# Expert weights of a pair loaded as one 4 MB transfer instead of two of 2 MB

**Trace summary.** How to read it: one execution, slowest core, us unless ns; L and a number is a source line. 1 busy time by engine, 2 the same in 40 slices (tenths; PEclk the granted TensorE clock), 3 DMA queues, 4 the chain that set the end, 5 groups by cost and what they waited for, 6 DMA issues and landing times. The chain is left out here.

```text
span 2047.3 us, 28212 instructions
## 1 busy us (share of the span) xinstructions
PE 1773.3 (87%) x11242; PEld 976.4 (48%) x11242; DVE 612.4 (30%) x1555; ACT 318.9 (16%) x710; POOL 176.2 (9%) x276
## 2 busy tenths in 40 slices
PE   6998877888699999999879987778876999999996
PEld 3555555665344443444345555556553443344343
DVE  3035466545111101110030345675441101110112
ACT  1111233213010000000021213331131000000001
POOL 0002021120100000000000030222010000000000
PEclk8999878998799999999989998899978999999998
DMA  8553000014889999999876520000249999999996
GB/s 320 209 226 123 32 1 1 17 37 170 355 345 429 426 426 428 426 427 427 373 278 233 206 99 16 2 2 17 102 177 378 390 427 426 428 426 426 428 426 260
DMA packets 51362, 529.47 MB, mean 259 GB/s; under 512 B 5952, under 2 KB 8000, under 8 KB 16192
## 3 DMA queue, kind: packets, MB, share of 16 engines
q1 hardware_dynamic: 45648, 513.50, 60.8%
q10 hardware_dynamic: 3888, 8.33, 1.1%
q0 software_dynamic: 1728, 6.29, 0.8%
HBM read 513.42 MB, written 14.68 MB: 258 GB/s over the span
## 5 line engine op out<-in xcount | busy, mean ns | idle before, releaser
L1617 PE MATMUL bank<-arena 128*64 128x512 f32 x2048 | 468.1, 611 | 46.7 <-DMA arena<-in_exp_w 42.0
L1617 PEld LDWEIGHTS bank<-arena 128*64 128x64 f32 x2048 | 162.2, 140 | 345.2 <-issue 345.1
L491 PE MATMUL bank<-arena 128*128 128x385 f32 x704 | 241.1, 500 | 3.5 <-ACT arena L932 3.5
L1650 PE MATMUL bank<-arena 128*64 128x512 f32 x1024 | 231.0, 604 | 0.5 <-DVE arena L1735 0.5
L1733 DVE TENSOR_TENSOR arena<-arena,bank 128x512 f32<-128x512 f32 x32 | 22.0, 687 | 584.8 <-ACT arena L1758 584.8
L893 POOL TENSOR_TENSOR arena<-arena,const 128x256 f32<-128x256 f32 x168 | 123.3, 758 | 695.9 <-DVE arena L1237 563.2
L1624 PE MATMUL bank<-arena 128*128 128x384 f32 (+2 forms) x768 | 180.0, 385 | 1.4 <-ACT arena L1762 1.4
L491 PEld LDWEIGHTS bank<-arena 128*128 128x128 f32 x704 | 134.9, 195 | 95.0 <-issue 9.8
L1624 PEld LDWEIGHTS bank<-arena 128*128 128x128 f32 x768 | 121.1, 191 | 57.8 <-issue 24.3
L1650 PEld LDWEIGHTS bank<-arena 128*64 128x64 f32 x1024 | 71.5, 138 | 137.6 <-issue 137.6
L1797 POOL COPY arena<-arena 128x512 f32 x60 | 36.8, 614 | 841.7 <-PE bank L1617 700.1
(11 more groups left out here) (279 smaller groups left out, 1753.4 us busy)
## 6 DMA issues: line engine op xcount, KB each, us to landing
arena<-in_exp_w SPq DMA_DIRECT2D x200, 2048.0 KB, 16.7
arena<-in_w_mod SPq DMA_DIRECT2D x48, 1024.0 KB, 5.4
arena<-in_w_in SPq DMA_DIRECT2D x22, 1024.0 KB, 8.4
xrows<-arena SPq DMA_DIRECT2D x24, 256.0 KB, 3.6
arena<-in_w_out SPq DMA_DIRECT2D x8, 768.0 KB, 4.3
arena<-xrows ACTq DMA_DIRECT2D x12, 512.0 KB, 15.0
const<-in_const SPq DMA_DIRECT2D x1, 2245.5 KB, 11.1
arena<-in_w_rest SPq DMA_DIRECT2D x2, 1024.0 KB, 4.9
```

Of the source, the lines that this page charges most:

```text
L491: last = mm(b[:, 0:W - 2], w[:, c, j * P:(j + 1) * P], hT[:, c, 1:W - 1], start=(c == 0), stop=(c == KC - 1))
L1617: last = mm(b[HALF[j], :], Xg[:, c, j, :], unit[2 * m + j][:, c * DE:(c + 1) * DE], start=(c == 0), stop=(c == KC - 1))
L1650: last = mm(b[HALF[j], :], hidT[:, f_, j, :], unit[4 + j][:, lo:lo + 512], start=(f_ == 0), stop=(f_ == FC - 1))
```

**Starting point.**

| what | value |
|---|---|
| median of 3 runs | 2051.27 us (2047.51 to 2052.2) |
| the profiled execution's own time | 2049.11 us |
| its span | 2047.3 us |
| TensorE (PE) busy | 1773.3 us, 87% |
| weight loads into TensorE (PEld) busy | 976.4 us, 48% |
| VectorE (DVE) busy | 612.4 us, 30% |
| ScalarE (ACT) busy | 318.9 us, 16% |
| transfers, all queues | 51362 packets, 529.47 MB |
| loads of expert weights | 200 of 2048 KB, median 16.7 us from issue to landing |
| TensorE's idle time ahead of an up product until expert weights landed | 42.0 us, 24 times |

**Reference program.**

```python
def grouped_expert_mlp(xf, e_idx, e_w, w1, w3, w2):   # cut: the sorting of tokens into blocks
    ...
    def expert_block(args):
        x_blk, e = args
        hid = jax.nn.silu(x_blk @ w1[e]) * (x_blk @ w3[e])
        return hid @ w2[e]
    yb = lax.map(expert_block, (xb, block_exp)).reshape(n_slots, d)
    y = jnp.zeros((n_tok + 1, d), xf.dtype).at[slot_tok].add(yb * slot_w[:, None])
    return y[:n_tok]
# w1, w3: 32 x 1024 x 512 per layer; w2: 32 x 512 x 1024 per layer
```

**Patch.** The host lays the weights of the two experts of a pair side by side, so that one row of the HBM tensor holds 32 KB: 16 KB of the first expert and then 16 KB of the second. Two neighbouring buffers become one destination (`both`), of 32 KB in each partition. Each pair of 2 MB loads becomes one of 4 MB, with one semaphore in place of two. The moments of issue, what each load waits for, and the products stay as they are.

```diff
         unit = [arena[:, m_at + i * 4096:m_at + (i + 1) * 4096] for i in range(6)]
+        both = [arena[:, m_at + m * 8192:m_at + (m + 1) * 8192] for m in range(3)]
...
                     for m, name in ((1, "exp_w3"), (0, "exp_w1")):
-                        for j in range(2):
-                            sp.dma_start(unit[2 * m + j], a[name][bass.ds((layer * N_EXP + j) * P, P), :])\
-                              .then_inc(sem("first_loaded"), 16)
+                        sp.dma_start(both[m], a[name][bass.ds(layer * (N_EXP // 2) * P, P), :])\
+                          .then_inc(sem("first_loaded"), 16)
...
-                    def load(i, m, j):
-                        src = a[("exp_w1", "exp_w3", "exp_w2")[m]][bass.ds((layer * N_EXP + i * 2 + j) * P, P), :]
-                        sp.dma_start(unit[2 * m + j], src).then_inc(sem(f"unit{2 * m + j}"), 16)
+                    def load(i, m):
+                        src = a[("exp_w1", "exp_w3", "exp_w2")[m]][bass.ds((layer * PAIRS + i) * P, P), :]
+                        sp.dma_start(both[m], src).then_inc(sem(f"both{m}"), 16)
...
                     with sp.Fori(1, PAIRS) as i:
                         full_b(sp, i - 1, B_UP)
-                        for j in range(2):
-                            load(i, 1, j)
+                        load(i, 1)
                         full_a(sp, i - 1, A_UP)
-                        for j in range(2):
-                            load(i, 0, j)
+                        load(i, 0)
                         full_a(sp, i - 1, A_DOWN)
-                        for j in range(2):
-                            load(i, 2, j)
+                        load(i, 2)
...
-                            for j in range(2):
-                                loaded(i, m, j)
+                            loaded(i, m)
                             for c in range(KC):
                                 for j in range(2):
                                     last = mm(b[HALF[j], :], Xg[:, c, j, :], unit[2 * m + j][:, c * DE:(c + 1) * DE],
...
+    def by_pairs(x):
+
+        return x.reshape(L * N_EXP // 2, 2, P, -1).transpose(0, 2, 1, 3).reshape(L * N_EXP // 2 * P, -1)
...
-        "exp_w1": pieces(i["exp_w1"].reshape(L * N_EXP, D, DE), DE),
-        "exp_w3": pieces(i["exp_w3"].reshape(L * N_EXP, D, DE), DE),
-        "exp_w2": pieces(i["exp_w2"].reshape(L * N_EXP, DE, D), D),
+        "exp_w1": by_pairs(pieces(i["exp_w1"].reshape(L * N_EXP, D, DE), DE)),
+        "exp_w3": by_pairs(pieces(i["exp_w3"].reshape(L * N_EXP, D, DE), DE)),
+        "exp_w2": by_pairs(pieces(i["exp_w2"].reshape(L * N_EXP, DE, D), D)),
```

More of the change, by code:

```diff
@@ L861, in _ @@
                     sp.wait_ge(sem("rows_cleared"), 16 * 2 * ROW_TILES)
-                    sp.wait_ge(sem("first_loaded"), 64)
+                    sp.wait_ge(sem("first_loaded"), 32)
                 @block.gpsimd
@@ L1536, in _ @@
                 def _(sp):
-                    def load(i, m, j):
-                        src = a[("exp_w1", "exp_w3", "exp_w2")[m]][bass.ds((layer * N_EXP + i * 2 + j) * P, P), :]
-                        sp.dma_start(unit[2 * m + j], src).then_inc(sem(f"unit{2 * m + j}"), 16)
-                    for j in range(2):
-                        load(0, 2, j)
+                    def load(i, m):
+                        src = a[("exp_w1", "exp_w3", "exp_w2")[m]][bass.ds((layer * PAIRS + i) * P, P), :]
+                        sp.dma_start(both[m], src).then_inc(sem(f"both{m}"), 16)
+                    load(0, 2)
                     with sp.Fori(1, PAIRS) as i:
                         full_b(sp, i - 1, B_UP)
-                        for j in range(2):
-                            load(i, 1, j)
+                        load(i, 1)
                         full_a(sp, i - 1, A_UP)
-                        for j in range(2):
-                            load(i, 0, j)
+                        load(i, 0)
                         full_a(sp, i - 1, A_DOWN)
-                        for j in range(2):
-                            load(i, 2, j)
+                        load(i, 2)
                     full_b(sp, LAST, B_UP)
-                    for j in range(2):
-                        load(0, 1, j)
+                    load(0, 1)
                     full_a(sp, LAST, A_UP)
[L1558 to L1561, removed]
+                    load(0, 0)
+                    for m in range(2):
+                        sp.wait_ge(sem(f"both{m}"), 16 * PAIRS)
                 @block.tensor
@@ L1591, in all_rows, with loaded @@
                         pe.wait_ge(sem("xd_b_emptied"), ROW_TILES + 1)
-                    def loaded(i, m, j):
+                    def loaded(i, m):
                         if m == 2:
-                            pe.wait_ge(sem(f"unit{2 * m + j}"), i * 16 + 16)
+                            pe.wait_ge(sem(f"both{m}"), i * 16 + 16)
                         elif not (isinstance(i, int) and i == 0):
-                            pe.wait_ge(sem(f"unit{2 * m + j}"), i * 16)
+                            pe.wait_ge(sem(f"both{m}"), i * 16)
                     def up(i):
@@ L1640, in down @@
                     def down(i):
-                        for j in range(2):
-                            loaded(i, 2, j)
+                        loaded(i, 2)
                         emptied_b(pe, i, B_HT)
```

**Effect.** New time over old: 1.0059, so slower.

The kernel with 4 MB transfers takes 2062.19 us (median of six runs, 2058.77 to 2065.3) against 2050.61 us for the kernel before on the same chip: a ratio of 1.0059, 95% interval 1.0046 to 1.0072. The change costs about 12 us. The profiled execution was the fastest of the six: 2058.77 us, with a span of 2057.0 us against 2047.3 us before. In the lines that follow an up product is L1610, a down product L1642 and the scatter L1617.

The account below looks back on a forecast made before the run. The prediction took the weight transfers to bound the expert sweep, some 30 pairs at 29.5 us, about 890 us. Longer rows would save 0.1 to 0.3% of that, 1 to 3 us, giving 2049 us, range 2036 to 2062 us.

Parts of the forecast that it names:

- no clear change as the likeliest case: Whole kernel: time within 0.2% of the kernel before, chance 0.48; faster by over 0.2% had 0.30, slower 0.22.
- Only the rate of the stream, or a gap in it, can move this stage.: Expert sweep: weight transfers set the pace, 29.5 us per pair, some 30 pairs about 890 us of the span.
- The same bytes at the same moments; TensorE waited for both halves already.: Weight loads in the sweep: same bytes, moments and buffers, so the merged semaphore makes nothing start earlier or later.
- The gain of a longer row, 1 to 3 us.: Weight stream in the sweep: doubling rows again brings 0.1 to 0.3% of 890 us, less than the previous doubling.
- The way to a slower kernel that was named: Weight stream: 32 KB rows about 1% slower, 0.3 us per pair, 9 us over 30 pairs; slower kernel's chance 0.22.

**Why the prediction was wrong.**

The forecast was 2049 us, between 2036 and 2062 us, with no clear change as the likeliest case; measured were 2062.19 us against 2050.61 us, 0.59% slower by the ratio of the runs.

**The main cause.** The longer weight packets delay the row stores at the start of each expert sweep, and the first pair waits for them. There GpSimd stores the tokens' 768 rows of 4 KB, ordered by expert, and ScalarE waits for the last of them before the first pair's activation. TensorE's wait for that pair's result went from 25.7 us to 50.4 us over the two layers, 24.7 us more, while the rest of the sweeps gained 8.5 us. With only three of each layer's 48 weight loads put back to rows of 16 KB, in two transfers of 2 MB each and in the new host layout, the wait was 28.6 us, close to the 25.7 us before, and the kernel took 2039.63 us, 0.39% less than the kernel before (2047.07 us beside it). That shows the place, and that the layout is not the cause. With rows of 16 KB throughout, in the old layout and still one transfer of 4 MB, the wait was 29.3 us and the kernel took 2046.51 us, as before: so the size of the transfer is not the cause either. What the two runs have in common is the shorter packet.

**"Only the rate of the stream, or a gap in it, can move this stage."** The prediction took the whole expert sweep as paced by the weight transfers. This step failed. It holds from about the fourth pair on: the first two distances between scatters, the additions to the token sums of which there is one for each pair, were 26.94 to 27.06 us in both kernels, and only the later ones fell with the faster stream, from 29.5 to 29.2 us. The step was drawn from windows inside the sweep, and the first pair has another limit: the landing of the last of 768 rows of 4 KB, which ScalarE awaits before its first activation. The list of waits of the kernel before held the sign, 25.7 us in two waits of up to 12.9 us on VectorE, each longer than any single wait for weights (2.3 us at most).

**"The same bytes at the same moments; TensorE waited for both halves already."** True of the weights, but not of the transfers beside them. What a longer packet costs a transfer on another queue was put at nothing, without a reason; it measured 12.4 us per layer. Per layer the wait was 8.0 us with the three loads in packets of 8 KB, 12.9 us with 16 KB at 0.615 us each, and 25.2 us with 32 KB at 1.218 us. From 16 to 32 KB that is about 20 us for each microsecond of packet, as if some 20 weight packets went ahead of the last rows; this is an estimate from two points. Loads of 32 KB rows into 64 partitions, with packets of 2.57 us, gave 50.8 us, but there 430 of the 768 rows started only as the whole weight stream ended, so that point does not test the estimate. The Trainium skill, in "DMA: Bandwidth & Descriptors", section "Queues, rings and completion order", says that each engine takes its queues in turn and switches only between packets. The counts of packets agree with that rule: while both kinds were queued, 338 row packets started beside 299 weight packets with the loads into 64 partitions, and 535 beside 544 with the 8 KB packets while the rows were brought back. The records do not name the engine of a packet, so the turns on one engine were not seen themselves, and why the last rows are few and late (53 after the first 12 us, 24 before) stays open.

**The gain of a longer row, 1 to 3 us.** The direction was right and the size too small. A packet of 32 KB took 1.218 us against twice 0.615 us, the stream went from 427 to 432 GB/s, and the sweeps gained 8.5 us. The prediction compared rows of 8 KB and 16 KB and concluded that another doubling brings less. That comparison rested on short bursts early in the kernel, in slices of 1.1 us that alternate between 422 and 430 GB/s, which is too coarse to exclude 1%. By the medians of the packet records the second doubling brought more: 0.309 us for 8 KB, 0.615 for 16 KB (0.5% below twice as much) and 1.218 for 32 KB (1.0% below).

**The way to a slower kernel that was named**, rows of 32 KB streaming 1% slower and ending at 2060 us, gave nearly the measured time for a reason that did not occur. The stream was about 1% faster, so the near agreement is luck.

**What to carry to other kernels.**

In this kernel a larger packet on the bulk queue delayed the small transfers on another queue: packets of 1.218 us in place of 0.615 us made the wait for the row stores 12.4 us longer per layer. Before lengthening rows, look for small transfers that run beside the stream and that some engine waits for to the last row, and keep the bulk rows short there; here the other 45 of 48 loads of a layer kept the long rows and their gain. Read the waits at the edges of a loop as well as in its middle: a wait that occurs twice can outweigh a gain spread over thirty pairs, here 24.7 us against 8.5.

**What the runs showed of the hardware that was not expected.**

Loads into 64 partitions with rows of 32 KB streamed at 206 to 208 GB/s with the DMA share full, against 432 GB/s for the same rows into 128 partitions; a packet took 2.57 us in place of 1.218 us, and the kernel 3032.27 us. The Trainium skill, in "DMA: Bandwidth & Descriptors", section "Rules for kernel authors", advises against two transfers to disjoint partition halves because they serialize. Two halves that only followed each other at the full rate would have kept 432 GB/s; here the stream of such halves ran at half the rate, so in this run serializing was not the whole loss.

Shorter packets beside the row stores are not better without end. With three loads of each layer in packets of 8 KB the slowest store landed after 14.3 us in place of 18.9, yet the loads that bring the rows back then had no time without weights beside them: TensorE waited 15.3 us for them, and the kernel took 2055.35 us, 0.38% more than the kernel before.
